# Final-norm scalings and shift adds spread over the first half of a software-pipelined iteration

**Profile.** How to read it: one execution, slowest core, us unless ns; L and a number is a source line. 1 busy time by engine, 2 the same in 40 slices (tenths; PEclk the granted TensorE clock), 3 DMA queues, 4 the chain that set the end, 5 groups by cost and what they waited for, 6 DMA issues and landing times.

```text
span 1402.0 us, 21349 instructions; the slowest of 8 cores (1383.2 to 1402.0 us)
## 1 busy us (share of the span) xinstructions
PE 1182.3 (84%) x6657; PEld 552.7 (39%) x6786; DVE 1020.8 (73%) x1459; ACT 741.6 (53%) x1261; POOL 769.1 (55%) x565
## 2 busy tenths in 40 slices
PE   2487775999999998999999989999999899997531
PEld 0133322444444443444444434444444444454310
DVE  1555538596969789888878897979797979676524
ACT  3035335556565655665656465656564665654421
POOL 0126403375758475666667566757575757665522
PEclk9998978999999999999999999999999999998765
DMA  9785675535342555253525653434246453331452
GB/s 293 227 273 160 176 198 171 148 120 138 98 128 90 158 184 148 91 141 113 138 76 148 206 168 82 149 98 155 71 153 182 156 136 123 77 121 31 132 157 81
DMA packets 157729, 199.62 MB, mean 142 GB/s; under 512 B 107306, under 2 KB 111402, under 8 KB 156596
## 3 DMA queue, kind: packets, MB, share of 16 engines
q1 hardware_dynamic: 157308, 197.16, 47.6%
q10 hardware_dynamic: 312, 1.10, 0.3%
HBM read 137.35 MB, written 35.45 MB: 123 GB/s over the span
## 4 chain that ended last, share of the span: by engine, by line
PE 39%; DVE 25%; issue 14%; DMA 11%; POOL 7%; ACT 2%; SPq 1%; DVEq 0%; POOLq 0%; ACTq 0%
PE bank L271 39%; DVE ST L1062 5%; DVE X L1020 4%; DMA X<-w_adaf 2%; DMA WOG<-w_ada 2%; POOL MIXA L1357 2%; DVE SG L1070 2%; DVE ATT L1031 2%; DVE MIXB L1106 2%; DVE XU L968 2%; DVE KI L1082 2%; DVE KT L1105 2%; DVE XU L976 2%; POOL SBF L1336 1%; DVE E L1096 1%
## 5 line engine op out<-in xcount | busy, mean ns | idle before, releaser
L271 PE MATMUL bank<-HT,Win 128*128 128x512 bf16 (+1 forms) x2655 | 594.1, 373 | 25.4 <-DVE WOG L952 5.5
L271 PEld LDWEIGHTS bank<-HT,Win 128*128 128x128 bf16 x2720 | 248.7, 99 | 306.6 <-issue 42.6
L271 PE MATMUL bank<-Win,HT 128*128 128x512 bf16 (+1 forms) x1009 | 239.3, 386 | 23.7 <-DMA HT<-XU 18.9
L1336 POOL TENSOR_TENSOR SBF<-ST,DEC 128x512 bf16<-128x512 f32 x124 | 184.5, 1492 | 50.8 <-DVE ST L1062 39.3
L1317 POOL TENSOR_TENSOR X<-X,SHF 128x1024 f32<-128x1024 f32 x64 | 166.5, 2612 | 77.1 <-DVE X L1020 77.1
L1062 DVE SCALAR_TENSOR_TENSOR ST<-ST,DEC,bank 128x128 f32<-128x128 f32 x496 | 138.5, 339 | 48.9 <-PE bank L271 39.4
L271 PE MATMUL bank<-WOG,MIXA 128*128 128x512 bf16 x512 | 134.6, 402 | 30.7 <-DVE WOG L1010 15.6
L271 PEld LDWEIGHTS bank<-Win,HT 128*128 128x128 bf16 (+1 forms) x1040 | 101.5, 99 | 139.6 <-issue 31.9
L1368 POOL TENSOR_TENSOR KI<-TH,EI 128x512 bf16<-128x512 f32 (+1 forms) x68 | 94.5, 1389 | 98.1 <-ACT EI L708 94.8
L1357 POOL TENSOR_TENSOR MIXA<-SG,KI 128x512 bf16<-128x512 f32 (+1 forms) x68 | 99.8, 1485 | 70.8 <-DVE KI L1082 70.8
L271 PE MATMUL bank<-WOG,MIXB 128*128 128x512 bf16 x495 | 125.7, 386 | 1.1 <-issue 0.2
(11 more groups left out here) (142 smaller groups left out, 1507.8 us busy)
## 6 DMA issues: line engine op xcount, KB each, us to landing
X<-xp SPq DMA_DIRECT2D x64, 512.0 KB, 6.6
yp<-X SPq DMA_DIRECT2D x64, 512.0 KB, 2.8
XU<-xp SPq DMA_DIRECT2D x63, 512.0 KB, 5.8
XU<-w_out SPq DMA_DIRECT2D x24, 512.0 KB, 4.6
X<-w_ada SPq DMA_DIRECT2D x8, 1024.0 KB, 8.5
X<-w_adaf SPq DMA_DIRECT2D x8, 1024.0 KB, 8.7
X<-w_in SPq DMA_DIRECT2D x6, 1024.0 KB, 14.5
WOG<-w_in SPq DMA_DIRECT2D x5, 1024.0 KB, 14.9
```

What stands on the lines that cost most here:

```text
L271: return nc.tensor.matmul(out, lhsT, rhs, start=start, stop=True, skip_group_check=True)
L1336: nc.gpsimd.tensor_tensor(SBF[:, n, :, :], S[:], dec.unsqueeze(2).broadcast_to([128, 4, 128]), ALU.mult).then_inc(s_sbf.sem, 1)
```

**Starting point.**

- time, median of 3 runs: 1396.79 us
- fastest run: 1395.7 us
- the profiled execution: its own time: 1404.02 us
- span of its slowest core (all cores 1383.2 to 1402.0): 1402.0 us
- PE busy: 1182.3 us (84%)
- DVE busy: 1020.8 us (73%)
- ACT busy: 741.6 us (53%)
- POOL busy: 769.1 us (55%)
- mean granted TensorE clock of that core: 0.947
- chain that ended last, by engine: PE 39%, DVE 25%, issue 14%, DMA 11%, POOL 7%

**Computes.**

```python
h = rmsnorm(x, norm_g) * (1 + scale) + shift
z = h @ w_in                       # u | v | ga | q | f | i | gb, 512 columns each
a_out = u * spatial_mix(layernorm(v)) * silu(ga)
# HGRN2, chunks: b = cumsum(log_f) in a chunk
att = mask(q_dec @ k_inv.T); dS = k_end.T @ v
S = decay * S + dS                 # state steps over the chunks
o = att @ v + q_dec @ S_start
b_out = rmsnorm(o) * silu(gb)
x = x + gate * (concat([a_out, b_out]) @ w_out)
y = rmsnorm(x, g_final) * (1 + scale_f) + shift_f     # final norm
```

**Change tried.** In each iteration scaling 0 goes ahead of `dve_nb`, scaling 1 behind state step 1, scaling 2 behind state step 3, and scaling 3 behind the first attention mask. On GpSimd the final norm's power `pool_rst2` goes ahead of that of v, shift add 0 goes behind the third bf16 state, and shift adds 1 and 2 stand ahead of the second part of the input norm's power. The tail's order stays.

```diff
@@ dve_iter
         for t in range(4):
             dve_bn(dve, g, t)
+        dve_fin(dve, q, 0)
         dve_nb(dve, g)
@@
         for n in range(4):
             dve_st(dve, p, n)
+            if n == 1:
+                dve_fin(dve, q, 1)
+            if n == 3:
+                dve_fin(dve, q, 2)
             if late:
                 dve_wout(dve, sq, 2 + n)
@@
         dve_att(dve, p, 0)
         dve_cast_f(dve, it, 6)
-        dve_fin(dve, q, 0)
+        dve_fin(dve, q, 3)
         dve_att(dve, p, 1)
-        dve_fin(dve, q, 1)
         dve_att(dve, p, 2)
         dve_cast_f(dve, it, 8)
         dve_cast_w(dve, it, 4)
         dve_att(dve, p, 3)
         dve_modr(dve, it, 1)
-        dve_fin(dve, q, 2)
         dve_cast_f(dve, it, 10)
-        dve_fin(dve, q, 3)
         dve_modr(dve, it, 2)
@@ pool_iter
         pool_cast_w(pool, it, 1)
+        pool_rst2(pool, q)
         pool_rsv(pool, g)
-        pool_rst2(pool, q)
@@
         for n in range(3):
             pool_sbf(pool, p, n)
+        pool_y(pool, q, 0)
         if not late:
             pool_rstd(pool, g + 1, 0)
@@
         pool_cast_w(pool, it, 4)
-        pool_y(pool, q, 0)
         pool_y(pool, q, 1)
+        pool_y(pool, q, 2)
         if not late:
             pool_rstd(pool, g + 1, 1)
-        pool_y(pool, q, 2)
         pool_y(pool, q, 3)
```

**Outcome.** New time over old: 1.0257, so slower.

The change makes the kernel slower: 1433.13 us (median of 4 runs, 1431.86 to 1444.37) against 1395.7, 1396.79 and 1406.29 us for the kernel before in the runs that belong to it, a ratio of 1.0257 with a 95% interval of 1.0175 to 1.034. That it is slower is clear of the noise; that it is slower by over 2% is not. Forecast were 1377 us, and 1395 us as the upper end. The profiled execution has a span of 1431.4 us on its slowest core (core 7); its own time is 1432.95 us.

A forecast was written before the change was run, and what follows sets the result against it. TensorE was taken to set the pace at clock 1.00, with short stops caused by VectorE. VectorE's chain ending 2.5 us earlier, less 0.5 to 1 us, left 1.8 us x 11 = 20 us: 1377 us, range 1362 to 1395.

The forecast's parts named there:

- the gain could only come from the stops that TensorE made in the second half of an iteration: Steady iterations, after 742 us: PE's waits for banks, 3.1 us x 11 ordinary iterations, at most 34 us to gain.
- scalings 0 and 1 are nearly free where they are put: VectorE: scaling 0 fits the 1.42 us wait for the statistics' power, scaling 1 (1.27 us) the 1.41 us before state step 2.
- 0.5 us had been allowed: Middle of the iteration: PE loses perhaps 0.5 us more if the statistics come later beside scaling 0.
- the first mask comes 1 to 1.5 us later: VectorE: scaling 2 and shift add 0 (2.36 us) are not free and put the first attention mask 1 to 1.5 us later.
- the place ahead of the mix products: GpSimd, 738.80 to 744.36: two shift adds no longer precede the mix products, so a 1.17 us wait goes.
- TensorE loses 0.5 to 1 us in the middle of the iteration: Second gate product: it reuses the first mask's bank; PE loses about 0.5 us, perhaps 0.5 more with later statistics.
- The slack of 0.8 us between the mask and TensorE's need of its bank: First mask's bank, freed at 728.99: the second gate product's 0.8 us of slack is used up.
- 1.8 us of gain stay in an ordinary iteration: Ordinary iteration: VectorE's chain ends about 2.5 us earlier, less 0.5 to 1 us; 11 x 1.8 = 20 us.
- a late iteration loses 1 us at worst, through later input loads: Three iterations beginning a sequence: two scalings delay weight scaling and next input loads, +1 us each at worst, about 0 summed.
- The way to the other side that the prediction named: Mid-iteration: later masks and state steps stall PE over 3 us, about 1402 us; slower by over 2% got 0.04.

**Why the prediction was wrong.**

The main cause of the slowdown is that two shift adds on GpSimd now run at the same time as VectorE's third input-norm pair in 7 of the 14 iterations of the steady part. The pair grows from 2.5 to 6.6 us, the first attention mask comes 6.3 us later in its iteration than before, TensorE stops for 3.2 us for that mask's PSUM bank, and its granted clock is 0.50 for over 2 us behind the stop. These seven iterations account for 28.6 of the 34.9 us by which the iterations grew. With those two adds moved a few instructions later, and nothing else undone, the kernel takes 1406.55 us instead of 1433.13 us, and the ratio to the kernel before falls from 1.0257 to 1.0053. The same collision made in the kernel before, by two adds on GpSimd whose results nobody uses, slows that kernel by a factor of 1.016, some 22 us.

Step by step:

- That the gain could only come from the stops that TensorE made in the second half of an iteration, at most 3.1 us in each of 11 iterations, 34 us in all: right in the place, too large in size. Those waits fell from 38.6 to 5.7 us over the span. But the iteration that the 3.1 us were read from is one of three in which GpSimd scales the state once more; the seven ordinary ones have 2.5 us of stops and iteration 15 has none, so there were 3 x 3.1 + 7 x 2.5 = 27 us to gain.
- That scalings 0 and 1 are nearly free where they are put: right for scaling 1 (with scaling 0 put behind the bias, state step 2 starts 3.9 us behind state step 0, as before), wrong for scaling 0. The wait for GpSimd's power that it was to fill did not end on time: the bias of the v norm now starts 3.3 us behind the start of the last statistics instead of 2.3 us, and takes 0.99 us instead of 0.16 us. TensorE waits 1.5 us or more for the normalised v in each ordinary iteration, where 0.5 us had been allowed. This term was mis-sized by 1 us, but it is not what made the kernel slow: with scaling 0 put behind the bias, and the collision left, the kernel takes 1440.48 us, since the masks come no earlier.
- That the first mask comes 1 to 1.5 us later: this is the step that failed. Measured are 6.3 us (34.2 us behind the first statistics against 27.9 us). Read along the timeline, state step 2 is 1.5 us late behind TensorE's wait for v, the start of the input norm another 0.7 us with scaling 2 and shift add 0, and the pair adds 4.1 us. The first two parts overlap: with the wait for v mostly taken away, VectorE waited 1.03 us for the power that GpSimd makes behind shift add 0, and the mask came no earlier. The sum followed where shift add 0 went and never asked what runs on VectorE while shift adds 1 and 2 run. They were read only as work taken away from the place ahead of the mix products, where it had cost 1.17 us (that wait did go). The rows of the kernel before already held the price: its own scaling 1 takes 3.00 us beside a shift add, and 1.27 us alone.
- That TensorE loses 0.5 to 1 us in the middle of the iteration: it lost 4.9 us of waiting and 1.5 us of clock. The slack of 0.8 us between the mask and TensorE's need of its bank was right for the iteration it was read from; in the ordinary ones, whose mask comes 0.7 us earlier, it is larger, and with the collision alone added to the kernel before a mask 3.2 us late stops TensorE for 1.6 us. It was overrun by a mask that came far later. That a stop of 3 us halves the clock was not in the sum at all, though a late iteration of the kernel before shows a stop of 3.6 us (core 2, ended at 831.72 us) and a clock of 0.51 from 833.3 to 836 us.
- That 1.8 us of gain stay in an ordinary iteration: in iterations 4, 8 and 12, where GpSimd has one more operation of 2.02 us ahead of the shift adds, which pushes them past the pair, the iteration falls from 72.12 to 70.27 us. That this is the forecast's number is in part luck. Those iterations had 3.1 us of stops to lose and now have 1.5 us, all for v. The ordinary ones, with the two adds moved away everywhere, take 70.8 us against 71.05 us before: TensorE waits 2.3 us in them (1.6 us for v, 0.7 us for the old causes) where it had waited 2.5 us.
- That a late iteration loses 1 us at worst, through later input loads: wrong in size and cause. It lost 2.65 us. With two scalings put between `w_out` scalings and state steps, TensorE waits 2.2 us on average in a late iteration for the banks of state steps, where it had hardly waited for them before; on the slowest cores state step 4 alone stops it for 2.8 us, in most cases with half the clock behind in the changed kernel. With the scalings put back among the masks in the late iterations alone, and the shift adds moved as well, the late iterations take 76.9 us on cores 0 to 3, against 80.7 us with the shift adds moved alone, and the slowest of these cores takes 1392.5 us against 1404.1 us.
- The way to the other side that the prediction named, "later masks and state steps stall PE by over 3 us", is what happened, in the seven ordinary iterations. It gave 1402 us for it, with 4 in 100 for a slowdown of over 2%, for want of an operation that would make the masks that late.

With the collision and the late scalings both gone the gain is some 3 us (1392.5 us against 1395.8 us, slowest of cores 0 to 3) and not 20, and the waits show where the rest went. Outside of TensorE's waits an ordinary iteration takes the same 68.5 to 68.6 us in the kernel before, with the shift adds moved, and with scaling 0 put behind the bias as well; the waits are 2.5, 2.3 and 2.1 us. New waits, for v above all, took the place of the old ones. Iteration 15, which had no wait, now has one of 2.4 us for v and takes 75.4 us instead of 71.5 us; with scaling 0 put behind the bias the wait is 1.4 us and the iteration 73.0 us. What stays open: no run puts `pool_rst2` back behind the power of v, though by the rows in the last section it is a part of the wait for v, and none tells apart what shift add 0 and scalings 1 and 2 cost ahead of the masks.

**What to carry to other kernels.**

When work on GpSimd is moved, look up what VectorE does at the new place and take its longest duration beside GpSimd from the trace, not its duration alone; the same goes for VectorE work that moves beside GpSimd. Work that frees an engine's late part can be worth nothing if it comes ahead of a result by which a PSUM bank comes free: read first what TensorE's next matmuls in the rotation wait for, and how much slack each has. Before a number read from one iteration is multiplied, look whether the iterations are alike: here 3.1 us were true of 3 of 11. A single stop of some 3 us of TensorE is to be counted at its length plus about 1.5 us of clock, while stops of 1 us cost only their length here.

**What the runs showed of the hardware.**

Two instructions that share nothing but their time held each other up by whole instructions. In the changed kernel, beside VectorE's third input-norm pair, the first of two shift adds starts at 664.30 us; one takes 2.35 us by itself, as the last of the same iteration does at 673.47 us. The first operation of VectorE's pair starts at 664.40 and ends at 667.73. Had it waited for the add to end at 666.65, 1.1 us would remain for its own work, near the 1.27 us that it takes undisturbed. The second operation ends at 671.01, 1.1 us behind the second add's end at 669.93, and takes 1.2 us undisturbed. This fits the Trainium skill, page "SBUF — State Buffer", section "Who interferes with whom": VectorE instructions with two SBUF inputs contend with GpSimd instructions that read SBUF, the ports that the two share are an exclusive lock, and the order of issue decides which of them is blocked. The trace agrees in its numbers (3.33 and 3.25 us against 1.27 and 1.23 us). That it is the port and not something else was not tried apart; two adds of 128x1024 f32 put into the kernel before, which shared no tile with these VectorE operations, stretched the pair to 2.87 and 2.80 us.

Operations of a fraction of a microsecond were stretched as well. Around the bias of the v norm the changed kernel has

```profile
642.77 1.27 DVE L1020 SCALAR_TENSOR_TENSOR X<-X,RST,GF 128x1024 f32<-128x1024 f32 x1
642.94 1.15 POOL L1297 TENSOR_SCALAR LNV<-MV 128x4 f32<-128x4 f32 x1 [2.88 <-DVE MV L986]
645.15 1.04 POOL L1338 TENSOR_TENSOR SBF<-ST,DEC 128x512 bf16<-128x512 f32 x1
645.21 0.99 DVE L994 SCALAR_TENSOR_TENSOR NB<-MV,RSV 128x4 f32<-128x4 f32 x1 [1.17 <-POOL RSV L1301]
```

where the kernel before has the same two small operations alone, in 0.19 us (LNV) and 0.16 us (NB). The first lies beside scaling 0; with scaling 0 put behind the bias it takes 0.19 us again. The second lies beside a bf16 state, which follows at once since `pool_rst2` went ahead, and still takes 0.99 us then; that this neighbour is the reason was not tried. Together they make the v norm's bias ready 1.8 us later.

TensorE's granted clock, looked up for 2 us behind each stop of over 1 us in iterations 2 to 15 (all cores of the traced runs, and cores 0 to 3 of the one with the scalings put back in the late iterations): it stayed at 1.00 behind all 600 stops of up to 1.8 us. Behind the 105 stops of 1.9 to 2.8 us it fell to 0.50 in about half of the cases, behind the 56 stops of 3.2 to 3.6 us for the mask in the changed kernel in 50, and behind the 56 of 4.6 to 4.8 us with scaling 0 moved in all.
